# Early SwiGLU chunks scaled in a second VectorE product, half-size weight units for three chunks, one norm's squares summed by matmul, and new priorities

**Profiler page.** How to read it: one execution, slowest core, us unless ns; L and a number is a source line. 1 busy time by engine, 2 the same in 40 slices (tenths; PEclk the granted TensorE clock), 3 DMA queues, 4 the chain that set the end, 5 groups by cost and what they waited for, 6 DMA issues and landing times.

```text
span 1537.8 us, 27075 instructions; the slowest of 8 cores (1534.7 to 1537.8 us)
## 1 busy us (share of the span) xinstructions
PE 1520.2 (99%) x8811; PEld 855.6 (56%) x8811; DVE 804.2 (52%) x1565; ACT 761.2 (49%) x1291; POOL 234.5 (15%) x440
## 2 busy tenths in 40 slices
PE   8999999999999999999999999999999999999998
PEld 5555555555555555555555555555555555555556
DVE  6332118887776766622152642047675897662114
ACT  4221136797856767411344431155884588551123
POOL 4110111101111111011111121121212111211110
PEclk9999999999999999999999999999999999999999
DMA  9999557786677775878876896465776555666453
GB/s 204 209 217 205 150 152 193 168 192 169 152 198 205 189 207 143 185 194 212 204 167 173 250 299 182 149 207 179 199 219 219 179 165 191 204 183 193 163 188 130
DMA packets 79033, 291.72 MB, mean 190 GB/s; under 512 B 8816, under 2 KB 8944, under 8 KB 78896
## 3 DMA queue, kind: packets, MB, share of 16 engines
q0 software_dynamic: 61616, 224.39, 59.0%
q1 hardware_dynamic: 17280, 65.61, 11.0%
HBM read 291.05 MB, written 61.30 MB: 229 GB/s over the span
## 4 chain that ended last, share of the span: by engine, by line
PE 95%; DMA 2%; DVE 2%; issue 1%; ACT 0%; POOL 0%; DVEq 0%; ACTq 0%; POOLq 0%; SPq 0%
PE P L721 95%; DMA wring<-wall 1%; DMA wsc<-wring 1%; DVE big L739 1%; DMA xs<-xin 1%; DVE hy L739 0%; DVE hy L753 0%; DVE fp L739 0%; ACT fp L735 0%; DVE hy L747 0%; DVE fp L753 0%; POOL xs L807 0%; POOL fp L979 0%; DVEq L1275 0%; ACT qp L735 0%
## 5 line engine op out<-in xcount | busy, mean ns | idle before, releaser
L721 PE MATMUL P<-hy,wring 128*128 128x416 bf16 (+2 forms) x6080 | 1092.5, 339 | 5.1 <-DVE hy L753 3.1
L721 PEld LDWEIGHTS P<-hy,wring 128*128 128x128 bf16 x6080 | 594.8, 98 | 477.9 <-issue 12.4
L735 ACT ACTIVATE fp<-P 128x416 f32<-128x416 f32 (+1 forms) x521 | 263.1, 514 | 615.7 <-PE P L721 604.0
L721 PE MATMUL P<-big,wring 128*128 128x416 bf16 (+3 forms) x2510 | 439.0, 331 | 0.0
L739 DVE TENSOR_TENSOR big<-P,fp 128x416 bf16<-128x416 f32 (+1 forms) x260 | 151.2, 586 | 384.2 <-PE P L721 371.3
L721 PEld LDWEIGHTS P<-big,wring 128*128 128x128 bf16 x2510 | 241.4, 98 | 179.5 <-issue 0.8
L784 POOL DMA_DIRECT2D wring<-wsc x300 | 158.5, 528 | 801.7 <-PE P L721 775.7
L739 DVE TENSOR_TENSOR fp<-fp 128x416 f32<-128x416 f32 (+2 forms) x211 | 119.9, 571 | 188.4 <-ACT fp L735 183.0
L735 ACT ACT_TABLE_LOAD x117 | 150.1, 1283 | 32.6 <-PE P L721 20.4
L784 POOL DMA_DIRECT2D wring<-wall x121 | 64.4, 552 | 445.1 <-PE P L721 424.9
L753 DVE SCALAR_TENSOR_TENSOR hy<-xs,par_sb,fp 128x416 bf16<-128x416 f32 (+1 forms) x120 | 72.1, 671 | 19.7 <-ACT fp L735 19.7
(11 more groups left out here) (50 smaller groups left out, 429.6 us busy)
## 6 DMA issues: line engine op xcount, KB each, us to landing
wring<-wsc POOLq DMA_DIRECT2D x300, 512.0 KB, 4.9
wring<-wall POOLq DMA_DIRECT2D x115, 512.0 KB, 8.0
wsc<-wring SPq DMA_DIRECT2D x100, 512.0 KB, 7.3
yout<-big SPq DMA_DIRECT2D x6, 832.0 KB, 7.3
xs<-xin SPq DMA_DIRECT2D x4, 832.0 KB, 8.3
xs<-xin POOLq DMA_DIRECT2D x7, 416.0 KB, 14.2
xs<-xin POOLq DMA_DIRECT2D x2, 832.0 KB, 47.7
yout<-big SPq DMA_DIRECT2D x2, 800.0 KB, 11.4
```

What stands on the lines that cost most here:

```text
L721: ins = e.matmul(o, ev(lhs_list[k]), ev(rhs_list[k]), start=(start and k == 0), stop=(stop and k == nk - 1))
L735: return S.op("act", lambda e: e.activation(out=ev(out), in_=ev(in_), func=func, **kw), reads, writes, dur, tbl=TBL.get(func), prio=prio)
```

**Starting point.**

| | us |
|---|---|
| median of 3 runs | 1540.36 |
| lowest, highest | 1539.73, 1541.9 |
| profiled execution, its own time | 1539.34 |
| its span on the slowest core | 1537.8 |
| TensorE (PE) matmul busy | 1520.2 (99%) |
| VectorE (DVE) busy | 804.2 (52%) |
| ScalarE (ACT) busy | 761.2 (49%) |
| GpSimd (POOL) busy | 234.5 (15%) |

**Reference program.**

```python
def _rmsnorm(x, g):
    y = x * lax.rsqrt(jnp.mean(x * x, axis=-1, keepdims=True) + EPS) * g
def _swiglu(x, w_gate, w_up, w_down):
    return (jax.nn.silu(x @ w_gate) * (x @ w_up)) @ w_down
def _layer(x, buf_a, buf_b, h0, p):
    x = x + 0.5 * _rmsnorm(_swiglu(_rmsnorm(x, p['g_ffn1_pre']), ...), p['g_ffn1_post'])
    m, nba, nbb, hl = _mixer(_rmsnorm(x, p['g_mix_pre']), buf_a, buf_b, h0, p)
    x = x + _rmsnorm(m, p['g_mix_post'])
    x = x + 0.5 * _rmsnorm(_swiglu(_rmsnorm(x, p['g_ffn2_pre']), ...), p['g_ffn2_post'])
# D_MODEL 1024, D_FF 2816; 2080 tokens per core (16 meta, 2048 prompt, 16 sample)
```

**Change tried.** For the early chunks, the silu factor is no longer multiplied by rv on GpSimd; VectorE multiplies it by the up product from PSUM into an f32 tile, and a second VectorE product with rv, at a later priority, writes the hidden chunk. Hidden chunks 0, 1 and 2 come as separate half units for gate and up, where before only chunk 0 did; the counters that go by units (JOIN, HEAD, X1_UNIT, RG_AFTER) follow, and every one of these halves takes a ring slot. The norm ahead of the mixer of stream 1 sums its squares by eight accumulating matmuls with a matrix of constants, where VectorE added them and one matmul followed. The constant matmuls at the start go from 86 to 114. Derived parameters are computed after a later weight unit. The scheduler's own model of transfers and matmuls gets other constants, and all four priority tables and the class offsets are new (the tables of numbers are left out below).

```diff
--- before.py
+++ after.py
@@ -41,140 +41,143 @@
 NSWSEM = 10
 NF = 14
 NQ = 4
-JOIN = 7
-HEAD = 4
+NHALF = 3
+JOIN = 9
+HEAD = 6
 TAIL_AHEAD = 0.0
 TAIL_OC = 3
 TAIL_A = 280
-WARM = (42, 6, 6, 4, 4, 24)
+WARM = (50, 14, 14, 8, 4, 24)
 EARLY = {0: 2, 1: 3}
-X1_UNIT = 2
+X1_UNIT = 3
 RAW_PRIO = -600.0
+LATE_PRIO = 0.0
+SUM_PE = ((1, 2),)
 X2_AFTER = 1
-RG_AFTER = 12
+RG_AFTER = 14
 
 LAGS = [
...
 STARTS = [
...
 LOADS = [
...
 ENDS = [
...
@@ -211,9 +214,9 @@
 def _unit_list():
 
     u = []
-    u.append(("GQ", 0, 1024, 8))
-    u.append(("GQ", 1, 1024, 8))
-    for i in range(1, HC):
+    for i in range(2 * NHALF):
+        u.append(("GQ", i, 1024, 8))
+    for i in range(NHALF, HC):
         u.append(("GU1", i, 2048, 16))
     for i in range(11):
         u.append(("DN1", i, 2048, 16))
@@ -242,7 +245,7 @@
     _o += _n
 WTOT = _o
 NUNITS = len(UNIT_LIST)
-KEEP_F32 = [u < 7 for u in range(NUNITS)]
+KEEP_F32 = [u < JOIN for u in range(NUNITS)]
 PHASE_OF = {"GQ": "F1", "GU1": "F1", "DN1": "F1", "MA": "MAG", "MG": "MAG", "MO": "MOW", "WO": "MOW",
             "GU2": "F2", "DN2": "F2"}
 
@@ -252,13 +255,13 @@
     return list(zip(STARTS[g], ENDS[g], LOADS[g]))
 
 
-CLASSES = {"first": (0, -106.93),
-           "load": (0, 103.1),
-           "out": (0, 5.27),
-           "post": (1, -19.21),
-           "pre": (1, -32.86),
-           "weights": (2, 9.8),
-           "work": (0, 44.63)}
+CLASSES = {"first": (0, -254.74),
+           "load": (0, 96.85),
+           "out": (0, -39.18),
+           "post": (1, -47.52),
+           "pre": (1, -99.13),
+           "weights": (2, -19.73),
+           "work": (0, 54.75)}
 
 
 def _fm(w, cols):
@@ -272,7 +275,7 @@
     wall = np.empty(128 * WTOT, np.float32)
     for (kind, i, n, _), off in zip(UNIT_LIST, UNIT_OFF):
         if kind == "GQ":
-            parts = [_fm(w[("w_ffn1_gate", "w_ffn1_up")[i]], slice(0, 128))]
+            parts = [_fm(w[("w_ffn1_gate", "w_ffn1_up")[i % 2]], slice(i // 2 * 128, (i // 2 + 1) * 128))]
         elif kind in ("GU1", "GU2"):
             f = kind[-1]
             parts = [_fm(w[f"w_ffn{f}_{x}"], slice(i * 128, (i + 1) * 128)) for x in ("gate", "up")]
@@ -304,6 +307,7 @@
 DMA_RATE = 20e3
 HW_TURN = 0.82
 DMA_LAT = 2.25
+FAST = (11.0, 40.0, 1.28)
 PRI_EPS = 0.05
 STRICT = False
 OVERLAP = {"act": 0.10, "dve": 0.08}
@@ -473,11 +477,12 @@
 
         def dma_rates():
 
+            f = FAST[2] if FAST[0] <= dma_now < FAST[1] else 1.0
             busy = [q for q in queues if queues[q]]
             if len(busy) == 2:
                 p, h = queues["pool"][0][0].xfer, queues["sp"][0][0].xfer
-                return {"pool": p / (p + HW_TURN * h), "sp": HW_TURN * h / (p + HW_TURN * h)}
-            return {q: 1.0 for q in busy}
+                return {"pool": f * (p / (p + HW_TURN * h)), "sp": f * (HW_TURN * h / (p + HW_TURN * h))}
+            return {q: f for q in busy}
 
         def dma_advance(t):
             for q, r in dma_rates().items():
@@ -721,7 +726,7 @@
                     ins = e.matmul(o, ev(lhs_list[k]), ev(rhs_list[k]),
                                    start=(start and k == 0), stop=(stop and k == nk - 1))
                 return ins
-            dur = nk * (n / 2400.0 + 0.0018)
+            dur = nk * (n / 2400.0 + 0.0025)
             return S.op("pe", fn, reads, writes, dur, prio=prio)
 
         def act(out, in_, func, n, reads, writes, bias=None, scale=None, psum=False, prio=None):
@@ -838,6 +843,11 @@
                              [ps] + (["warm_pe"] if st.i == 0 else []), start=(kc == 0), stop=(kc == KC - 1))
                 if st.i == 0:
                     keep_warm(WARM[KC // 2])
+            elif (st.i, gvi) in SUM_PE:
+                for kc in range(KC):
+                    sq = newq()
+                    act(sq[0:m], xs_view(st, kc, o, n), AF.Square, m, [R_xs(st, kc)], [sq])
+                    mm_group(ps[0:m], m, [ones[:, :]], [sq[0:m]], [sq, "ones"], [ps], start=(kc == 0), stop=(kc == KC - 1))
             else:
                 acc = newf()
                 act(acc[0:m], xs_view(st, 0, o, n), AF.Square, m, [R_xs(st, 0)], [acc])
@@ -956,7 +966,7 @@
 
             s = st.s
             m = st.n - o
-            raw = o == 0 and hc < EARLY.get(st.i, 0) and S.key[1] < HC + 1
+            raw = o == 0 and hc < EARLY.get(st.i, 0) and S.key[1] < HC + NHALF
             if raw:
                 rhs = [xgbf[s][:, k, 0:m] for k in range(KC)]
                 rd = [R_xg(k, s) for k in range(KC)]
@@ -976,10 +986,11 @@
                 S.prio, S.key = RAW_PRIO + hc, None
                 tt(g32[0:m], pG[0:m], rv[0:m], ALU.mult, m, [pG, rv], [g32])
                 act(sg[0:m], g32[0:m], AF.Silu, m, [g32], [sg])
-                S.op("pool", lambda e: e.tensor_tensor(out=ev(sg[0:m]), in0=ev(sg[0:m]), in1=ev(rv[0:m]), op=ALU.mult),
-                     [sg, rv], [sg], 0.25 + m * 0.0022)
-            else:
-                act(sg[0:m], pG[0:m], AF.Silu, m, [pG], [sg], psum=True)
+                tt(g32[0:m], pU[0:m], sg[0:m], ALU.mult, m, [pU, sg], [g32])
+                S.prio = LATE_PRIO
+                tt(hid[s][:, hc, 0:m], g32[0:m], rv[0:m], ALU.mult, m, [g32, rv], [R_hid(hc, s)])
+                return
+            act(sg[0:m], pG[0:m], AF.Silu, m, [pG], [sg], psum=True)
             tt(hid[s][:, hc, 0:m], pU[0:m], sg[0:m], ALU.mult, m, [pU, sg], [R_hid(hc, s)])
             if st.last and o == st.o and hc == HC - 1 and S.key[1] > HC + 1:
                 act(cst[:, 2:3], cst[:, 0:1], AF.Ln, 1, [R_hid(hc, s), "cst"], ["warm"])
@@ -1130,10 +1141,10 @@
             i = st.i
             half, which = divmod(idx, 2)[::-1]
             if kind == "GQ":
-                if idx == 0:
+                if half == 0:
                     held[i] = w
                 else:
-                    at(g, u, "work", st, gu, st, 0, (held[i], 0), (w, 0), 0)
+                    at(g, u, "work", st, gu, st, which, (held[i], 0), (w, 0), 0)
             elif kind == "GU1":
                 at(g, u, "work", st, gu, st, idx, (w, 0), (w, KC * 128), 0)
             elif kind in ("DN1", "DN2"):
@@ -1227,16 +1238,16 @@
                 first(-998.0 + u, load_x, STREAMS[1], ["pool"], [])
             head.append(first(-998.0 + u, issue_unit, 0, u))
         S.prio, S.key = 0.0, None
-        ts(dpar[:, 0:8], par[:, 14 * 8:15 * 8], 0.5, None, ALU.mult, None, 8, ["par", ("wl", 0, HEAD - 1)], ["dpar0"])
-        ts(dpar[:, 8:16], par[:, 15 * 8:16 * 8], 0.5, None, ALU.mult, None, 8, ["par", ("wl", 0, HEAD - 1)], ["dpar1"])
-        act(dpar[:, 16:24], par[:, 16 * 8:17 * 8], AF.Exp, 8, ["par", ("wl", 0, HEAD - 1)], ["dpar2"], scale=-1.0)
+        ts(dpar[:, 0:8], par[:, 14 * 8:15 * 8], 0.5, None, ALU.mult, None, 8, ["par", ("wl", 0, HEAD + 8)], ["dpar0"])
+        ts(dpar[:, 8:16], par[:, 15 * 8:16 * 8], 0.5, None, ALU.mult, None, 8, ["par", ("wl", 0, HEAD + 8)], ["dpar1"])
+        act(dpar[:, 16:24], par[:, 16 * 8:17 * 8], AF.Exp, 8, ["par", ("wl", 0, HEAD + 8)], ["dpar2"], scale=-1.0)
         ts(dpar[:, 16:24], dpar[:, 16:24], 1.0, None, ALU.add, None, 8, ["dpar2"], ["dpar2"])
         act(dpar[:, 16:24], dpar[:, 16:24], AF.Ln, 8, ["dpar2"], ["dpar2"])
         ts(dpar[:, 16:24], dpar[:, 16:24], -RG_C, None, ALU.mult, None, 8, ["dpar2"], ["dpar2"])
-        ts(dpar[:, 24:32], par[:, 1 * 8:2 * 8], 0.5, None, ALU.mult, None, 8, ["par", ("wl", 0, HEAD - 1)], ["dpar3"])
-        ts(dpar[:, 32:40], par[:, 5 * 8:6 * 8], 0.5, None, ALU.mult, None, 8, ["par", ("wl", 0, HEAD - 1)], ["dpar4"])
+        ts(dpar[:, 24:32], par[:, 1 * 8:2 * 8], 0.5, None, ALU.mult, None, 8, ["par", ("wl", 0, HEAD + 8)], ["dpar3"])
+        ts(dpar[:, 32:40], par[:, 5 * 8:6 * 8], 0.5, None, ALU.mult, None, 8, ["par", ("wl", 0, HEAD + 8)], ["dpar4"])
         ts(dpar[:, 40:48], dpar[:, 16:24], 0.5, None, ALU.mult, None, 8, ["dpar2"], ["dpar5"])
-        ts(dpar[:, 48:56], par[:, 3 * 8:4 * 8], 0.5, None, ALU.mult, None, 8, ["par", ("wl", 0, HEAD - 1)], ["dpar6"])
+        ts(dpar[:, 48:56], par[:, 3 * 8:4 * 8], 0.5, None, ALU.mult, None, 8, ["par", ("wl", 0, HEAD + 8)], ["dpar6"])
         shared = []
         for g, members in enumerate(GROUPS):
             if g != 1:
```

**Predicted.** TensorE was taken to bound the kernel. Savings of 1.4 (gap), 1.7 (second dip), 1.0 (first dip) and about 1.0 us (later idle), less 1.2 us of matmuls, sum to 3.9 us: 1536.5 us, range 1531 to 1542.

**Effect.** The kernel needs nearly the same time, 0.22% less.

The changed kernel takes 1537.77 us against 1541.0 us for the kernel before in the same comparison (medians of 20 executions each). The ratio is 0.9978, 95% interval 0.997 to 0.9986: about 3.4 us faster (1541.0 x 0.0022). In the profiled executions the medians of the two dies' core spans went from 1536.2 and 1536.4 us to 1533.3 and 1533.5 us.

What follows compares the result with a forecast made beforehand.

Steps and rivals of the forecast that it cites:

- later norm: Between 200 and 400 us, squares by matmul: 7 further matmuls cost 1.2 us, about 1.0 us of 1.9 us idle goes.
- first dip of the clock: Granted clock averaging 0.83 from 10 to 20 us, behind idle gaps; more constant matmuls fill them, saving 1.0 us.
- second dip: Granted clock averaging 0.83 from 40 to 50 us, behind the idle gap there; 1.7 us to be saved.
- the gap near 41 us: TensorE's 2.01 us idle gap ending at 41.34 us on VectorE's norm; a shorter chain was to save 1.4 us.
- an earlier start that was not counted: In the first 50 us, half units bring the second and third chunk's first matmuls forward; nothing was counted for them.
- the replacement at no cost: Second scale as a VectorE product, about 0.57 us per early chunk, five in all, put back behind urgent work.
- its way to the other side: Six half units occupy ring slots, later weight waits, five VectorE products before the norm: 5 us lost, 1545 us; slower 0.14.

**Why the prediction was right.**

The forecast was 1536.5 us, 1531 to 1542, 3.9 us faster; measured were 1537.77 us and 3.4 us. The direction and the place, the first 50 us and one later norm, were right. That the sum came so close is partly luck: of its 3.9 us, 1.0 us for a first dip of the clock showed no price, and 1.7 us for a second dip fell on two of eight cores; the gap near 41 us gave 0.6 us more than forecast, the later norm 0.9 us more, and 0.9 us came from an earlier start that was not counted.

**The main cause.** TensorE stood 2.00 us on every core near 41 us, since the eight VectorE products that write the scaled norm of stream 1 ended only at 41.20 us (slowest core). They took 9.57 us from the first to the last on every core: 4.6 us as they take in one block, 2.4 us because three of them ran beside a GpSimd product and took 1.45 us where the others took 0.64, and 2.6 us for other products between them. The new order runs them as one block that ends at 34.78 us, and the gap is gone on every core. With these eight products alone put first on VectorE, and the GpSimd product kept, the gap was gone too and the kernel ran at 0.9971 of the time before (0.9958 to 0.9983); the whole change gives 0.9978 (0.997 to 0.9986). The gain from closing this gap is not told apart from the whole measured gain.

**The gap was seen, its cause only in part.** The prediction took 1.4 us from the gap, because the change takes a GpSimd product of 1.19 us and its issue off the chain into it; the VectorE products that replace it were to stand behind urgent work, at no cost. All 2.00 us went. GpSimd did hold the norm up, and by more than its one step on the chain: 2.4 us, through the three slowed products. But with that product's replacement alone on the kernel before, the last norm product ended 13.4 us after the start of TensorE's dense stretch (chunk matmuls without a break, from 28.2 us on average up to the gap), for 13.5 us in the kernel before: four more VectorE products had come to stand among the eight and took back what GpSimd gave. There 8 matmuls that need no norm moved ahead of the wait and cut it to 0.51 us (0.998, 0.9971 to 0.999). So the step that failed is the replacement at no cost: where it stands on VectorE decides, and it was the new order of the eight, not the removal of the GpSimd product, that closed the gap. With the GpSimd product put back into the changed kernel the gap did not return (0.9984, 0.9974 to 0.9994), since GpSimd then ran ahead of the block and behind it. By their sizes, the 2.4 us or the 2.6 us alone would have covered the gap; this is an estimate, as no run takes away one of them and leaves the other.

VectorE did not wait here; it worked through what the order gave it. On that order the Trainium skill says ("DVE: scalar operands, raw-bit mode, write accounting and state across instructions", Flops that outlive an instruction): "The DVE's queue is one in-order queue". The trace agrees: five of the eight norm products were done by 36.21 us, four chunk products came next, and the last three of the eight followed from 38.13 us on.

**The first clock dip showed no price.** The prediction took 1.0 us for more constant matmuls between 10 and 20 us. With the constants alone on the kernel before, the granted clock there went to 1.00 on six of eight cores, and the time stayed (1.0, 0.9989 to 1.0011). With the old number of constants in the changed kernel it fell to 0.56 to 0.75 on all eight, and the time was 0.9983 (0.9969 to 0.9997) of before, not told apart from the changed kernel. What ends this stage is the arrival of stream 1's scaled input: with the faster clock the wait for it was longer (0.80 to 1.36 us on one core), and the dense stretch behind it began at 28.37 us on average, for 28.24.

**The second dip was real but rare.** The prediction took 1.7 us for the clock of 0.83 behind the gap. For a core that has the dip the size is right: with the constants alone raised, the same 200 matmuls behind the gap took 37.01 us on a core at 0.83 and 35.33 us on one at 1.00. But in the kernel before it stood on the profiled core and one other; six of eight cores show 1.00 there with the same 2.00 us gap. Where the gap was closed or cut to 0.51 us, no core shows the dip. It can have lengthened the slowest core only where it fell on it.

**The later norm came out better.** For its squares by matmul, 1.0 us of idle time saved between 200 and 400 us was expected for 1.2 us of matmuls. All 8 cores had 1.88 or 1.89 us idle there before and 0.13 us or less after, so the net is 0.7 us saved where 0.2 us lost was forecast. This part was read from the two traces; it was not run alone, and the new tables moved work there too.

**Waits for weights later on.** The prediction had these only as its way to the other side. TensorE's idle time from 400 to 1500 us is 0.61 us in the kernel before and 1.82 us in the changed one (means of 8 cores, one execution each); on the slowest core after, 2.6 us are for weights. That the change brings them is not shown: the kernel before with more constants alone, its 2.00 us gap and its time unchanged, has 1.81 us (six cores), most of it for weights where it is longest. In the changed kernel they go with the core: the one with 2.98 us spans 1535.5 us, the one with 0.01 us spans 1530.7 us.

**The sum.** Per core, in the two profiled executions: 2.0 us at the gap, 0.4 us for the second dip (1.7 us on two of eight), 1.9 us at the later norm, and 0.9 us because 55 chunk matmuls, those ahead of the dense stretch before, are done at 27.4 us for 28.2 (means), less 1.2 us of matmuls and 1.2 us of waits, is 2.8 us; the die medians fell by 2.9 us. What gives the 0.9 us (half units or the order of the first input pieces) was not tried by itself.

**What to carry to other kernels.**

When a saturated TensorE stops for one operand, look first at where that operand's producer stands in its own engine's fixed order, and at how long each of its instructions took there. Here the same product took 0.64 us alone and 1.45 us beside GpSimd, and a sum of the chain's steps did not show it. Moving eight products ahead of the ones that could wait gave a time not told apart from the whole change's. Time won early in a stage that waits for input data, a better clock included, goes into the next wait, so price it by what ends the stage.

**What the runs showed of the hardware.**

In the kernel before, on all 8 cores, the three norm products of stream 1 on VectorE that ran beside a GpSimd product of f32 tiles took 1.45 us, where the other five took 0.64, and ended 0.45 us after the GpSimd product. Chunk products on VectorE that read PSUM (P) kept 0.57 to 0.59 us beside GpSimd, in the run with the norm first and in the changed kernel with GpSimd's product put back, on all 8 cores.

The same 2.00 us idle gap, behind 11.6 us of dense matmuls, was followed by a granted clock of 0.83 (10 us mean, part of it at 1.2 GHz and the rest at 2.4) on two of eight cores in the kernel before and by 1.00 on the other six; with more constants it was two of six. Half a microsecond of idle time in the same place left it at 1.00 on all eight.
